# Value rows in scratch: lead and rest side by side, one row per token, in a hybrid attention and state-space layer

## The chip, the cores and the metric

The kernel runs on the 8 cores of one Trainium2 chip; every core runs the same program on its own data. The metric is the device time in microseconds (us) of the slowest core. TensorE's clock is told as the granted clock: 1.00 is 2.4 GHz, 0.50 is 1.2 GHz.

## What is computed

One layer with three token mixers side by side, for 2048 tokens of width 1024 in float32. The reference, cut to what matters here:

```python
def hybrid_layer(x, ...):
    h = rmsnorm(x, norm_g)
    proj = h @ w_in                      # all branches, gates and merge gates
    y_mla = mla_branch(cq, ckv, kpe, ...) # 8 heads, k and v from a rank-128 latent, rotary part of 32
    y_fox = fox_branch(fq, fk, fv, ff, ...) # 8 heads of 64, cumulative log forget gates
    y_s5 = s5_branch(s5u, ...)            # 32 groups, 64-dim complex state
    merged = sigmoid(m_mla) * o_mla + sigmoid(m_fox) * o_fox + sigmoid(m_s5) * o_s5
    return x + merged @ w_out

# attention, for both branches, per head and block of queries
    p = jax.nn.softmax(logits, axis=-1)
    outs.append(jnp.einsum('bhqk,bkhd->bqhd', p, v[:, :kv_end]))
```

The change concerns `v`, the values of the 8 fox heads and of the 8 latent heads.

## The kernel before

Each core owns 256 of the 2048 tokens as queries and computes keys and values for all 2048 by itself; there is no traffic between cores. Every product of float32 values is made of three: a value is split into a `lead` (rounded to float32r) and a `rest`, and rest x lead, lead x lead and lead x rest are summed. So all keys, queries and values exist twice.

Four stages follow each other: `own_side` (queries and gates of the core's own tokens), `key_side` (keys, values and the input u of the state-space part, for all tokens), `attend` (16 heads of attention, with the state-space part between), `merge`. What a stage hands on goes through scratch tensors in device memory.

`key_side` takes 16 tiles (NT) of 128 tokens (P). In tile t TensorE makes the groups l, k, v, u of the projection and, from the latent, `up` (keys and values of the latent heads). ScalarE scales and rounds (the leads), VectorE makes the rests and the norms, TensorE turns keys so that the head's dimension lies on partitions, GpSimd makes the rest of x. Line numbers in the loop: ScalarE's `lead_of_x` (L925) rounds the x of tile t+2, in the loop of tile t behind the copy of u (L997) and ahead of the copies of `up` into `kv` (L1006); it waits for the load of `key_xT` (L153). ScalarE writes the value leads at L990 (fox, `fv`) and L975, L1012 in the last tile (latent, `mv`), VectorE the rests at L1171 and L1099. L938 and L1105 are leads and rests of the turned keys `fk`, `mn`, `mp`.

All loads and stores of `key_side` stand in one queue in program order, SP's. Per tile: load x of tile t+2 (L153) and its token-major copy (L770), store fv lead and rest (L774), store u (L794), wait for mv, store mv lead and rest (L774), fk lead and rest (L799), mn (L802), mp (L805). There is one SBUF buffer for each of these outputs, so ScalarE and VectorE wait for the store of tile t-1 before they write tile t. Values are stored with VH = 66 columns a head (64 values and two columns of ones or zeros, which give the softmax's sum), as `(H, P, NT, VH)`: the store of a tile is 128 x 8 runs of 264 bytes for the lead and as many for the rest, and a head's load is 128 rows of 4224 bytes, each of lead and rest. The keys `fk` and `mn` are stored as `(H, 64, S)`, in runs of 512 bytes.

`attend` works head by head, in 6 blocks of keys. SP loads keys two heads ahead (`load_keys`, L1343) and values one head ahead (`load_values`, L1316), into three and two buffers; at the start the order is keys of head 0, values of head 0, keys of head 1, parameters, keys of head 2, values of head 1. TensorE runs `window` (L1480, scores for the running maximum), `score` and `weigh` (L1529 to L1531, probabilities times values), with pieces of the state-space part between them, whose small matrices (`toep`) also go out and back through SP's queue.

Of the kernel before, what the change touches and what calls it, by code (L numbers as in the profile page):

```python
# [33 lines left out]
S = 2048  # L34
KD = D // P
NT = S // P
# [4 lines left out]
H = 8  # L41
# [643 lines left out]
def key_side(nc, a, keep):  # L685
# [7 lines left out]
    with ExitStack() as ctx:  # L693
# [25 lines left out]
        fv_out = [m.sb(f"fv_{n}", [P, H, VH], F32R) for n in ("lead", "rest")]  # L719
        mv_out = [m.sb(f"mv_{n}", [P, H, VH], F32R) for n in ("lead", "rest")]  # L720
# [40 lines left out]
        with nc.Block() as block:  # L761
            @block.sync
            def _(sp):
# [22 lines left out]
                for t in range(NT):  # L786
# [5 lines left out]
                    store_values(t, fv_out, ("fv_lead", "fv_rest"), fv_stored)  # L792
# [3 lines left out]
                    store_values(t, mv_out, ("mv_lead", "mv_rest"), mv_stored)  # L796
# [17 lines left out]
                sp.wait_ge(fv_stored, 32 * NT)  # L814
                sp.wait_ge(mv_stored, 32 * NT)
# [3 lines left out]
            def _(pool):  # L819
# [17 lines left out]
                for out in (fv_out, mv_out):  # L837
                    for tile, value in zip(out, (1.0, 0.0)):
                        src = ones[:, 0:2].unsqueeze(1).to_broadcast([P, H, 2])
                        pool.tensor_scalar(tile[:, :, HD:], src, 0.0, value, ALU.mult, ALU.add).then_inc(consts, 1)  # L840
# [70 lines left out]
            def _(act):  # L911
# [40 lines left out]
                for t in range(NT):  # L952
# [17 lines left out]
                    else:  # L970
# [3 lines left out]
                        act.wait_ge(mv_stored, 32 * (t - 1))  # L974
                        nc.scalar.activation(mv_out[0][:, :, 0:HD], kv[:, :, NOPE:], ACT.Copy).then_inc(mv_lead, 1)  # L975
# [11 lines left out]
                    act.wait_ge(fv_stored, 32 * t)  # L987
                    if t == 0:
                        act.wait_ge(consts, 6)
                    nc.scalar.activation(fv_out[0][:, :, 0:HD], v_ps[:, :].rearrange("p (h d) -> p h d", d=HD), ACT.Copy,  # L990
# [20 lines left out]
                act.wait_ge(mv_stored, 32 * t)  # L1011
                nc.scalar.activation(mv_out[0][:, :, 0:HD], kv[:, :, NOPE:], ACT.Copy).then_inc(mv_lead, 1)  # L1012
# [4 lines left out]
            def _(dve):  # L1017
# [64 lines left out]
                def mla_key(t):  # L1082
# [6 lines left out]
                    dve.wait_ge(mv_stored, 32 * t)  # L1089
# [9 lines left out]
                    tt(mv_out[1][:, :, 0:HD], kv[:, :, NOPE:], mv_out[0][:, :, 0:HD].bitcast(F32), ALU.subtract).then_inc(mv_rest, 1)  # L1099
# [52 lines left out]
                for t in range(NT):  # L1152
# [17 lines left out]
                    dve.wait_ge(fv_stored, 32 * t)  # L1170
# [1024 lines left out]
```

## Time and profile before

| | |
|---|---|
| time before, median of 3 runs | 1266.9 us (1265.08 to 1279.57) |
| profiled execution: span of the slowest core (core 0) | 1231.2 us |
| median less that span | 35.7 us |
| spans of all 8 cores | 1201.0 to 1231.2 us |
| busy: TensorE / VectorE / ScalarE / GpSimd | 1019.7 / 649.6 / 454.4 / 287.5 us |
| moved by DMA | 172.98 MB in 150438 packets, 140 GB/s |
| start of attention's loads | 681.4 us |

The span is from the first to the last instruction of a core; the time of a run contains also what lies before and behind it. No time of the profiled execution itself was kept, so its span is set against the median of the runs. A busy share is an average over stages of different kinds, so the rows below are read by stage.

### The profile page before, as it was taken

The numbers are of one execution on the slowest core, as the hardware profiler recorded it, in microseconds if no ns is written. First come the engines' busy times: TensorE is split into PE (matmuls) and PEld (weight loads), VectorE is DVE, ScalarE is ACT, GpSimd is POOL, SyncE is SP. The second block draws the span as 40 slices with busy tenths as digits, with TensorE's granted clock in tenths as the row PEclk, the third lists the DMA queues.
The fourth block names the chain that finished last, engine by engine and source line by source line (L and its number), as shares of the span: only waits on it lengthen the run. The fifth ranks groups of instructions, "written<-read, shape, count | busy, mean of one in ns | idle before, by whom it ended". The sixth has DMA issues, their size and how long they took to land. (4 is left out here: it accounts for less than half of the span.)

```text
span 1231.2 us, 14152 instructions; the slowest of 8 cores (1201.0 to 1231.2 us)
## 1 busy us (share of the span) xinstructions
PE 1019.7 (83%) x5018; PEld 830.7 (67%) x5018; DVE 649.6 (53%) x1383; ACT 454.4 (37%) x803; POOL 287.5 (23%) x276
## 2 busy tenths in 40 slices
PE   3979865996799779877981299999999989889798
PEld 3867644785687557666770167777777878778677
DVE  3788627533333334234543233755373787987384
ACT  4466436322232223223331224242424256346441
POOL 2104713000000001001000252453233365542000
PEclk9989886998899889988995555575656688889799
DMA  6746756499889989997999842443344457552671
GB/s 213 253 151 211 220 209 196 113 122 112 141 175 102 99 163 134 116 116 137 129 92 133 201 121 73 92 101 83 92 110 110 111 127 156 160 127 54 244 282 38
DMA packets 150438, 172.98 MB, mean 140 GB/s; under 512 B 74248, under 2 KB 120720, under 8 KB 145440
## 3 DMA queue, kind: packets, MB, share of 16 engines
q1 hardware_dynamic: 146224, 157.22, 64.5%
q0 software_dynamic: 4144, 14.86, 4.1%
q8 instruction: 40, 0.66, 0.2%
q14 instruction: 30, 0.25, 0.1%
HBM read 116.67 MB, written 55.38 MB: 140 GB/s over the span
## 5 line engine op out<-in xcount | busy, mean ns | idle before, releaser
L1644 ACT ACTIVATE at_probs<-at_st 128x512 f32<-128x512 f32 (+1 forms) x96 | 50.6, 527 | 239.0 <-PE at_st L1514 127.4
L1740 DVE TENSOR_REDUCE at_chunk_max<-at_s 128x1 f32<-128x512 f32 x96 | 65.0, 690 | 128.3 <-PE at_s L1480 68.4
L824 POOL TENSOR_TENSOR ke_x_rest<-key_xT,ke_x_lead 128x1024 fp32r<-128x1024 f32 x16 | 38.5, 2404 | 385.8 <-ACT ke_x_lead L925 385.8
L1030 DVE TENSOR_SCALAR ke_stat<-ke_stat 128x1 f32<-128x1 f32 x16 | 2.4, 152 | 217.2 <-ACT ke_junk L930 217.2
L113 PE MATMUL ow_blk<-ow_w_rest,ow_x_lead 128*128 128x512 f32 (+1 forms) x176 | 73.1, 416 | 33.3 <-DVE ow_w_rest L508 33.3
L1510 PE MATMUL at_st<-at_q_rest,at_k_lead 64*128 64x128 f32 (+7 forms) x256 | 97.1, 379 | 1.5 <-DVEq L1754 1.5
L1512 PE MATMUL at_st<-at_q_lead,at_k_lead 69*128 69x128 f32 (+7 forms) x256 | 96.2, 376 | 0.0
L1480 PE MATMUL at_s<-at_k_lead,at_q_lead 69*128 69x512 f32 (+1 forms) x96 | 50.3, 575 | 42.9 <-DMA at_q_rest<-scratch_q_rest 35.6
L1529 PE MATMUL at_o<-at_p_lead,at_v_rest 128*66 128x256 f32 (+3 forms) x256 | 83.1, 333 | 3.0 <-DVE at_p_rest L1760 1.8
L1511 PE MATMUL at_st<-at_q_lead,at_k_rest 64*128 64x128 f32 (+7 forms) x256 | 85.2, 333 | 0.0
L1760 DVE TENSOR_TENSOR at_p_rest<-at_probs,at_p_lead 128x512 fp32r<-128x512 f32 (+1 forms) x96 | 75.5, 787 | 6.5 <-ACT at_p_lead L1645 5.1
L508 DVE SCALAR_TENSOR_TENSOR ow_w_rest<-ow_w_raw,gain,ow_w_lead 128x512 fp32r<-128x512 f32 (+1 forms) x88 | 62.5, 773 | 30.8 <-ACT ow_w_lead L424 30.5
L1510 PEld LDWEIGHTS at_st<-at_q_rest,at_k_lead 64*128 64x128 f32 (+1 forms) x256 | 59.8, 233 | 19.6 <-issue 10.5
L1530 PE MATMUL at_o<-at_p_rest,at_v_lead 128*66 128x256 f32 (+3 forms) x256 | 72.9, 293 | 0.0
L1531 PE MATMUL at_o<-at_p_lead,at_v_lead 128*66 128x256 f32 (+3 forms) x256 | 72.8, 293 | 0.0
L114 PE MATMUL ow_blk<-ow_w_lead,ow_x_lead 128*128 128x512 f32 (+1 forms) x176 | 71.6, 407 | 0.0
L115 PE MATMUL ow_blk<-ow_w_lead,ow_x_rest 128*128 128x512 f32 (+1 forms) x176 | 71.3, 405 | 0.0
L1512 PEld LDWEIGHTS at_st<-at_q_lead,at_k_lead 69*128 69x128 f32 (+1 forms) x256 | 59.7, 233 | 16.7 <-issue 10.4
L424 ACT ACTIVATE ow_w_lead<-ow_w_raw,gain 128x512 fp32r<-128x512 f32 (+1 forms) x88 | 55.5, 694 | 41.5 <-DMA ow_w_raw<-in_w_own 24.6
L925 ACT ACTIVATE ke_x_lead<-key_xT 128x1024 fp32r<-128x1024 f32 x16 | 16.9, 1058 | 135.0 <-DMA key_xT<-in_xT 128.1
L113 PEld LDWEIGHTS ow_blk<-ow_w_rest,ow_x_lead 128*128 128x128 f32 x176 | 36.1, 205 | 42.5 <-DVE ow_w_rest L508 20.7
L1511 PEld LDWEIGHTS at_st<-at_q_lead,at_k_rest 64*128 64x128 f32 (+1 forms) x256 | 64.3, 251 | 0.0
(402 smaller groups left out, 2821.7 us busy)
## 6 DMA issues: line engine op xcount, KB each, us to landing
ow_w_raw<-in_w_own SPq DMA_DIRECT2D x40, 512.0 KB, 5.7
me_w_raw<-in_w_mix SPq DMA_DIRECT2D x10, 1024.0 KB
key_xT<-in_xT SPq DMA_DIRECT2D x16, 512.0 KB, 7.6
ke_x_tok<-in_x SPq DMA_DIRECT2D x16, 512.0 KB
key_w<-in_w_key SPq DMA_DIRECT2D x24, 256.0 KB, 3.9
scratch_fv_lead<-ke_fv_lead SPq DMA_DIRECT2D x16, 264.0 KB, 11.4
scratch_fv_rest<-ke_fv_rest SPq DMA_DIRECT2D x16, 264.0 KB, 15.1
scratch_mv_lead<-ke_mv_lead SPq DMA_DIRECT2D x16, 264.0 KB, 6.0
```

The source lines that it names most:

```text
L113: nc.tensor.matmul(out, v[0](k), w[1](k), start=first and k == 0, stop=False)
L114: nc.tensor.matmul(out, v[0](k), w[0](k), start=False, stop=False)
L115: ins = nc.tensor.matmul(out, v[1](k), w[0](k), start=False, stop=last and k == blocks - 1)
L508: ins = v.scalar_tensor_tensor(out=w_rest[:, n % RING, k, 0:width], in0=w_raw[:, n % RING, k, 0:width], scalar=gain[:, row:row + 1], in1=w ...
L1510: nc.tensor.matmul(out, kl[0:r, ks], qr[0:r, qs], start=True, stop=False)
L1511: nc.tensor.matmul(out, kr[0:r, ks], ql[0:r, qs], start=False, stop=False)
L1512: ins = nc.tensor.matmul(out, kl[0:f, ks], ql[0:f, qs], start=False, stop=not diagonal)
L1529: nc.tensor.matmul(out, v_rest[i % 2][:, kt, :], p_lead[:, n % RING, ps], start=kt == 0, stop=False)
L1530: nc.tensor.matmul(out, v_lead[i % 2][:, kt, :], p_rest[:, n % RING, ps], start=False, stop=False)
L1531: ins = nc.tensor.matmul(out, v_lead[i % 2][:, kt, :], p_lead[:, n % RING, ps], start=False, stop=kt == NT - 1)
L1740: v.tensor_reduce(chunk_max[r, i % 2, t, w:w + 1], s_ps[use % 2][r, :], AX.X, ALU.max).then_inc(s_out, 1)
L1760: tt(p_rest[:, n % RING, 0:cols], probs[:, n % RING, 0:cols], p_lead[:, n % RING, 0:cols].bitcast(F32), ALU.subtract).then_inc(rest_ready, 1)
```

## The change

The scratch tensors `fv_lead`, `fv_rest`, `mv_lead`, `mv_rest` of shape (H, P, NT, VH) become two, `fv` and `mv`, of shape (NT, P, H, 2, VH): for every token one row of 8 x 2 x 66 floats, 4224 bytes, in which lead and rest of a head stand side by side. The SBUF tiles of `key_side` take the same form, so that the store of a tile is one DMA with one contiguous row per partition. In `attend` a head's values are one DMA into `v_both`, in runs of 2 x 66 floats, 528 bytes, 16 of them per partition; TensorE reads its lead and rest out of that tile. The semaphore counts follow (16 a tile and head instead of 32). The order of the queues and all computations stay.

```diff
-        fv_out = [m.sb(f"fv_{n}", [P, H, VH], F32R) for n in ("lead", "rest")]
-        mv_out = [m.sb(f"mv_{n}", [P, H, VH], F32R) for n in ("lead", "rest")]
+        fv_out, mv_out = (m.sb(n, [P, H, 2, VH], F32R) for n in ("fv", "mv"))
...
-                def store_values(t, out, names, stored):
-                    for src, name in zip(out, names):
-                        sp.dma_start(a[name].rearrange("h p t d -> t p h d")[t], src[:, :, :].bitcast(F32)).then_inc(stored, 16)
+                def store_values(t, src, name, stored):
+                    sp.dma_start(a[name][t], src[:, :, :, :].bitcast(F32)).then_inc(stored, 16)
...
-                        act.wait_ge(mv_stored, 32 * (t - 1))
-                        nc.scalar.activation(mv_out[0][:, :, 0:HD], kv[:, :, NOPE:], ACT.Copy).then_inc(mv_lead, 1)
+                        act.wait_ge(mv_stored, 16 * (t - 1))
+                        nc.scalar.activation(mv_out[:, :, 0, 0:HD], kv[:, :, NOPE:], ACT.Copy).then_inc(mv_lead, 1)
...
-        v_lead, v_rest = ([m.sb(f"v_{n}{b}", [P, NT, VH], F32R) for b in range(2)] for n in ("lead", "rest"))
+        v_both = [m.sb(f"v_both{b}", [P, NT, 2, VH], F32R) for b in range(2)]
...
-                    names = (("mv_lead", "mv_rest"), ("fv_lead", "fv_rest"))[x]
-                    for dst, name in zip((v_lead[i % 2], v_rest[i % 2]), names):
-                        sp.dma_start(dst[:, :, :].bitcast(F32), a[name][h]).then_inc(v_in[i % 2], 16)
+                    src = a[("mv", "fv")[x]].rearrange("t p h e d -> h p t (e d)")[h]
+                    sp.dma_start(v_both[i % 2][:, :, :, :].rearrange("p t e d -> p t (e d)").bitcast(F32), src).then_inc(v_in[i % 2], 16)
...
-                        nc.tensor.matmul(out, v_rest[i % 2][:, kt, :], p_lead[:, n % RING, ps], start=kt == 0, stop=False)
+                        nc.tensor.matmul(out, v_both[i % 2][:, kt, 1, :], p_lead[:, n % RING, ps], start=kt == 0, stop=False)
...
-                  f"fv_{part}": (H, P, NT, VH), f"mv_{part}": (H, P, NT, VH)}
+    split = {..., "fv": (NT, P, H, 2, VH), "mv": (NT, P, H, 2, VH)}
```

## Rows read from the trace of the kernel before

**Rows 1.** The page's slices: DMA share in tenths, and packets of the run.

```profile
DMA  6746756499889989997999842443344457552671
...
DMA packets 150438, 172.98 MB, mean 140 GB/s; under 512 B 74248, under 2 KB 120720, under 8 KB 145440
```

**Rows 2.** By stage: PE, PEld, DVE, ACT, POOL busy, clock, DMA share, GB/s.

```profile
229.00:603.00 374.00, 312.84 (x1508) 255.43 (x1507) 143.72 (x468) 105.98 (x222) 30.93 (x13) 0.92 0.94 129
...
603.00:681.00 78.00, 42.79 (x208) 34.56 (x206) 33.65 (x115) 21.91 (x42) 2.41 (x1) 0.79 1.10 103
...
681.00:724.00 43.00, 21.08 (x60) 13.39 (x60) 15.15 (x23) 10.70 (x12) 18.10 (x22) 0.50 0.81 207
...
724.00:1146.00 422.00, 403.50 (x2246) 333.07 (x2244) 265.11 (x471) 167.03 (x308) 168.88 (x119) 0.71 0.43 104
```

**Rows 3.** Waits in 229 to 603 us: total, times, longest.

```profile
ACT ke_x_lead L925 <- DMA key_xT<-in_xT: 128.1, 13, 16.2
```

**Rows 4.** Timeline of ScalarE: line 925 in all, then its starts.

```profile
L925 ACT ACTIVATE ke_x_lead<-key_xT x13: 1056/1060/1062, 253.8 to 602.5; 128x1024 fp32r<-128x1024 f32 x13
...
344.88 1.06 ACT L925 ACTIVATE ke_x_lead<-key_xT 128x1024 fp32r<-128x1024 f32 x1 [5.80 <-DMA key_xT<-in_xT]
...
368.55 1.06 ACT L925 ACTIVATE ke_x_lead<-key_xT 128x1024 fp32r<-128x1024 f32 x1 [6.39 <-DMA key_xT<-in_xT]
...
402.91 1.06 ACT L925 ACTIVATE ke_x_lead<-key_xT 128x1024 fp32r<-128x1024 f32 x1 [14.23 <-DMA key_xT<-in_xT]
...
435.20 1.06 ACT L925 ACTIVATE ke_x_lead<-key_xT 128x1024 fp32r<-128x1024 f32 x1 [14.07 <-DMA key_xT<-in_xT]
...
461.46 1.06 ACT L925 ACTIVATE ke_x_lead<-key_xT 128x1024 fp32r<-128x1024 f32 x1 [7.21 <-DMA key_xT<-in_xT]
...
486.28 1.06 ACT L925 ACTIVATE ke_x_lead<-key_xT 128x1024 fp32r<-128x1024 f32 x1 [7.53 <-DMA key_xT<-in_xT]
```

**Rows 5.** SP's queue in a long tile: start and length of issues.

```profile
412.70 0.36 SPq L774 DMA_DIRECT2D scratch_mv_lead<-ke_mv_lead  x1
...
425.33 1.14 SPq L153 DMA_DIRECT2D key_xT<-in_xT  x1
```

**Rows 6.** Busy time in a long tile, before and after TensorE runs dry.

```profile
396.00:408.00 12.00, 7.65 (x35) 5.86 (x34) 1.53 (x15) 3.76 (x8) 2.35 (x1) 1.00 1.30 154
...
409.00:416.00 7.00, 3.63 (x12) 2.89 (x13) 6.14 (x15) 2.99 (x7) 0.00 (x0) 0.53 0.54 47
```

**Rows 7.** DMA packets in 413:419, 446:447.4, 451.5:453.5, 422:424, 408:409, 143:146.5.

```profile
DMA packets 1966, 0.54 MB, mean 89 GB/s; under 512 B 1941, under 2 KB 1965, under 8 KB 1965
...
DMA packets 1193, 0.31 MB, mean 222 GB/s; under 512 B 1193, under 2 KB 1193, under 8 KB 1193
...
DMA packets 796, 0.41 MB, mean 206 GB/s; under 512 B 22, under 2 KB 795, under 8 KB 795
...
DMA packets 414, 0.20 MB, mean 101 GB/s; under 512 B 21, under 2 KB 414, under 8 KB 414
...
DMA packets 46, 0.06 MB, mean 61 GB/s; under 512 B 18, under 2 KB 18, under 8 KB 46
...
DMA packets 156, 1.43 MB, mean 407 GB/s; under 512 B 16, under 2 KB 16, under 8 KB 28
```

**Rows 8.** Timeline of the tail: ScalarE's waits, and attention's first load.

```profile
646.72 0.69 ACT L990 ACTIVATE ke_fv_lead<-ke_v,ke_rstd 128x512 fp32r<-128x512 f32 x1 [11.30 <-DMA scratch_fv_rest<-ke_fv_rest]
...
658.08 0.63 ACT L1012 ACTIVATE ke_mv_lead<-ke_kv 128x512 fp32r<-128x512 f32 x1 [4.72 <-DMA scratch_mv_rest<-ke_mv_rest]
...
681.42 0.52 SPq L1343 DMA_DIRECT2D at_k_lead<-scratch_fk_lead  x1
```

**Rows 9.** Start of attention: TensorE's two waits, and packets in 690:696.

```profile
693.54 0.77 PE L1480 MATMUL at_s<-at_k_lead,at_q_lead 69*128 69x512 f32 x1 [28.01 <-DMA at_q_rest<-scratch_q_rest]
...
710.74 0.80 PE L1480 MATMUL at_s<-at_k_lead,at_q_lead 69*128 69x512 f32 x1 [7.56 <-DMA at_q_rest<-scratch_q_rest]
...
DMA packets 413, 1.73 MB, mean 288 GB/s; under 512 B 63, under 2 KB 84, under 8 KB 333
```

More of the change, by code:

```diff
@@ L813, in _ @@
                 sp.wait_ge(cum_stored, 64)
-                sp.wait_ge(fv_stored, 32 * NT)
-                sp.wait_ge(mv_stored, 32 * NT)
+                sp.wait_ge(fv_stored, 16 * NT)
+                sp.wait_ge(mv_stored, 16 * NT)
                 sp.wait_ge(u_stored, 16 * NT)
@@ L837, in _ @@
                 for out in (fv_out, mv_out):
-                    for tile, value in zip(out, (1.0, 0.0)):
+                    for part, value in enumerate((1.0, 0.0)):
                         src = ones[:, 0:2].unsqueeze(1).to_broadcast([P, H, 2])
-                        pool.tensor_scalar(tile[:, :, HD:], src, 0.0, value, ALU.mult, ALU.add).then_inc(consts, 1)
+                        pool.tensor_scalar(out[:, :, part, HD:], src, 0.0, value, ALU.mult, ALU.add).then_inc(consts, 1)
                 for t in range(1, NT):
@@ L986, in _ @@
                     act.wait_ge(v_done, t + 1)
-                    act.wait_ge(fv_stored, 32 * t)
+                    act.wait_ge(fv_stored, 16 * t)
                     if t == 0:
                         act.wait_ge(consts, 6)
-                    nc.scalar.activation(fv_out[0][:, :, 0:HD], v_ps[:, :].rearrange("p (h d) -> p h d", d=HD), ACT.Copy,
+                    nc.scalar.activation(fv_out[:, :, 0, 0:HD], v_ps[:, :].rearrange("p (h d) -> p h d", d=HD), ACT.Copy,
                                          scale=scale).then_inc(v_lead, 1)
@@ L1010, in _ @@
                 nc.scalar.activation(st_m[:, 2, :], st_m[:, 1, :], ACT.Sqrt).then_inc(m_roots, 1)
-                act.wait_ge(mv_stored, 32 * t)
-                nc.scalar.activation(mv_out[0][:, :, 0:HD], kv[:, :, NOPE:], ACT.Copy).then_inc(mv_lead, 1)
+                act.wait_ge(mv_stored, 16 * t)
+                nc.scalar.activation(mv_out[:, :, 0, 0:HD], kv[:, :, NOPE:], ACT.Copy).then_inc(mv_lead, 1)
                 for part in (fox, nope, pe_):
@@ L1169, in _ @@
                     dve.wait_ge(v_lead, t + 1)
-                    dve.wait_ge(fv_stored, 32 * t)
-                    v.scalar_tensor_tensor(out=fv_out[1][:, :, 0:HD], in0=v_ps[:, :].rearrange("p (h d) -> p h d", d=HD),
-                                           scalar=rstd[:, t:t + 1], in1=fv_out[0][:, :, 0:HD].bitcast(F32),
+                    dve.wait_ge(fv_stored, 16 * t)
+                    v.scalar_tensor_tensor(out=fv_out[:, :, 1, 0:HD], in0=v_ps[:, :].rearrange("p (h d) -> p h d", d=HD),
+                                           scalar=rstd[:, t:t + 1], in1=fv_out[:, :, 0, 0:HD].bitcast(F32),
                                            op0=ALU.mult, op1=ALU.subtract).then_inc(v_out, 1)
@@ L1521, in weigh @@
                     if b == 0:
[L1522 removed]
+                        pe.wait_ge(v_in[i % 2], 16 * (i // 2 + 1))
                         if i:
@@ L1528, in weigh @@
                         ps = slice(e * width, (e + 1) * width)
-                        nc.tensor.matmul(out, v_rest[i % 2][:, kt, :], p_lead[:, n % RING, ps], start=kt == 0, stop=False)
-                        nc.tensor.matmul(out, v_lead[i % 2][:, kt, :], p_rest[:, n % RING, ps], start=False, stop=False)
-                        ins = nc.tensor.matmul(out, v_lead[i % 2][:, kt, :], p_lead[:, n % RING, ps], start=False, stop=kt == NT - 1)
+                        nc.tensor.matmul(out, v_both[i % 2][:, kt, 1, :], p_lead[:, n % RING, ps], start=kt == 0, stop=False)
+                        nc.tensor.matmul(out, v_both[i % 2][:, kt, 0, :], p_rest[:, n % RING, ps], start=False, stop=False)
+                        ins = nc.tensor.matmul(out, v_both[i % 2][:, kt, 0, :], p_lead[:, n % RING, ps], start=False, stop=kt == NT - 1)
                     ins.then_inc(weighted, 1)
```

13 lines of the change are left out of this document (6 added, 7 removed).

## The prediction

> **What bounds the kernel now.** I read the page's slices first, to find the stage in which the DMA engines and not TensorE are full. In [rows 1] the DMA digits stand at 9 from about a fifth to past half of the span, and nearly half of all packets (74248 of 150438) are under 512 bytes. The table by stage [rows 2] shows four stretches: the key stage proper (229 to 603 us, 13 tiles, DMA share 0.94, only 129 GB/s), its tail (603 to 681, share 1.10, 103 GB/s), the first loads of attention (681 to 724), and attention (724 to 1146: TensorE busy 403.5 of 422 us, DMA share 0.43). Attention is TensorE's; the key stage is where this change can act.
>
> Then I asked the chain of waits in the key stage [rows 3]: ScalarE waits 128.1 us in 13 waits at line 925 for the transfer of xT. The 13 starts of that line run from 253.8 to 602.5, so a tile takes 29.1 us on average, but the pattern (last five lines of [rows 4]) repeats every four tiles: two long periods (34.4 and 32.3 us) and two short ones (26.3 and 24.8). The same is seen at 254 to 369 and at 486 to 602, so there are six long periods of about 33.4 us and six short ones of about 24.7; the shortest of all is 23.7 us (344.88 to 368.55). The loop that closes a long period is seen in [rows 4, 5]. Line 925 runs at 402.91; behind it ScalarE and VectorE have mv ready for SP at 412.70; SP gets the issue of xT out at 425.33, behind mv, fk, mn and mp; line 925 of the next tile starts at its landing, 435.20. So from the issue of mv to the landing of xT there are 22.5 us, in which one queue works off 0.54 MB of values, 1.31 MB of keys in 512-byte pieces and 0.52 MB of xT. What lies ahead of xT in that queue sets the long period. TensorE is not the bound there: it runs dry, and the granted clock is 0.53 in 409 to 416 after 1.00 in 396 to 408 [rows 6], that is, mostly its lower level of 1.2 GHz.
>
> **The change part by part.** Stores: per tile four DMAs of 1024 packets of 264 bytes become two of 128 packets of 4224 bytes. The bytes stay: 0.54 MB for mv and 0.54 MB for fv. Only mv lies ahead of xT. fv is issued behind it, and its cover is the time in which line 925 waits and the work up to the next mv runs; if that cover were gone, ScalarE would wait at line 990 as it does in the tail, and no such wait stands in 229 to 603. The issue of two DMAs less on SP (0.36 us for mv's lead, [rows 5]) falls before the key packets are ready in part, and I count it at nothing.
>
> What does mv cost now? In a long tile 0.54 MB move in 413 to 419 at 89 GB/s, 6.0 us; in a short tile the same packets run at 222 GB/s, 2.4 us (first two lines of [rows 7]). What will it cost as 4224-byte rows? The trace has no such store. From above: one with 10752-byte rows (`par`) ran beside little else at 407 GB/s (last line of [rows 7]), so 1.3 us. From below: the 2048-byte rows of u in a long tile come to 61 GB/s, so 8.9 us, a loss of 2.9 us a tile. I take the first row scaled by what a long tile does to small packets (89/222 of 407 GB/s, 163 GB/s): 3.3 us, a gain of 2.7 us. I lean to that end because u's 61 GB/s is the last of a queue that is running out (46 packets in a microsecond), not a full one.
>
> A second effect is wanted too. The 512-byte key packets run at 206 GB/s in a short tile and 101 in a long one (third and fourth line of [rows 7]): 1.31 MB take 6.4 or 13.0 us. Something in memory is the limit in long tiles, and the value packets are part of the load on it. If they were its whole cause, 6.6 us more would come back; I take a quarter, 1.7 us. Together 4.4 us in each of six long periods: 26 us. In the six short periods xT is also awaited ([rows 4], 5.8 to 7.5 us before it), but the shortest one seen is only 1 us under their mean; I take 0.5 us each, 3 us.
>
> At this point a rule can be weighed. The two rows at full queue say that 264-byte packets at 222 GB/s are no slower than 512-byte ones at 206. The Trainium skill, page "DMA: Bandwidth & Descriptors", section Specifications, has 512 bytes as the least size for line rate, with a read-modify-write below it; the trace does not show that step between these two sizes. By the page's rate per engine (some 27 GiB/s, sixteen engines) mv would take an estimated 1.2 us, and the sum would gain some 13 us more over the six long tiles.
>
> The tail. For the last two tiles ScalarE waits 11.30 us at line 990 for the store of fv of the tile before, and 4.72 us at line 1012 for mv [rows 8]. These are direct waits for value stores. With values at about half the time but the key packets as before, I take 5 us of the first and 3 of the second. Behind them four value DMAs (1.08 MB) and the last keys drain until the first load of attention at 681.42; 1.08 MB at 89 against 163 GB/s is 5.5 us, of which some runs beside the last computations, so 4 us. Tail: 12 us (bounds: 0, and 25 if both waits and 9 us of draining go).
>
> Loads: two DMAs of 128 packets of 4224 bytes become one of 2048 packets of 528 bytes. In attention a head takes some 28 us (from 693.54 to 1146 by 16), and the DMA engines are busy 0.43 of it, some 12 us [rows 2]; values are issued a head ahead. Now 1.08 MB of them move at 288 GB/s, 3.8 us [rows 9]; in small packets at 206 GB/s 5.2 us, at the slow 101 GB/s 10.7 us. Even the latter leaves the share near 0.7, so the cover holds; it would be gone from some 20 us a load. Behind the issue on SP stand the stores and loads of the Toeplitz blocks, which TensorE needs five blocks later. Only at the start of attention is a load on the path: load_keys(1) is queued behind load_values(0), and TensorE waits for it 7.56 us, ended at 710.74 [rows 9]. I take 1.5 us of loss there (bounds 0 and 7). The Trainium skill, same page, section "How a descriptor splits into AXI transactions", speaks against this part: a run that doesn't start on a 256-byte boundary costs extra beats, up to 25 against 17 for about this size. As an estimate that makes 3.8 us into 5.7, and changes the total by half a microsecond.
>
> The wider tiles in SBUF leave every instruction of ScalarE, VectorE and TensorE at the same element counts: nothing. Semaphore counts halve with the DMAs: nothing. The first window (28.01 us of TensorE idle until 693.54) waits for keys of head 0, which are not behind values: nothing.
>
> Sum: 26 + 3 + 12 - 1.5 = 39.5 us. The profiled execution has a span of 1231.2 us, 35.7 under the median of 1266.9; that difference is taken as constant. 1231.2 - 39.5 = 1191.7, and with 35.7 about 1227 us.
>
> **The rivals.** (a) Bytes, not packets. In favour: 264 bytes run as fast as 512, and the 2048-byte rows of u no faster in long tiles. Against: `par` at 407 GB/s. Then the stores cost what they did, the start of attention loses 1.5 us, and the time is 1268.
> (b) The value stores are what makes a tile long. In favour: from 413 on mv is slow before any key packet of its tile has moved. Against: key packets are slow too, and every fourth tile's values run at 222 GB/s. Then long periods fall to 24.7 (6 x 8.7 = 52 us), short ones to 23.7 (6 us), the tail gives 25: 83 - 1.5 = 81.5, so 1185 us. The shortest period is the floor here; what is late next is TensorE.
> (c) Slower: 4224-byte rows go at the rate of u, 61 GB/s, while memory is slow. It decides wherever that rate is under the 89 GB/s of today. 2.9 us in six long tiles and in four value stores of the tail are 29 us, the start 1.5: 1297 us.
> (d) The change doesn't do what it says: the rows are cut into 264-byte packets all the same. Then the stores are as now: about 1268.
>
> **How the numbers follow.** Forecast 0.55, (a) 0.20, (b) 0.17, (c) 0.05, (d) 0.03. Two per cent, which is what a measurement of this kernel can tell from no change, is 25 us: below 1241.6 or above 1292.2. The forecast's own range is 1205 to 1247 (3.5 us added to or taken off each long tile), so a tenth of its chance lies within two per cent. Faster: 0.49 + 0.17 = 0.66. Same: 0.06 + 0.20 + 0.03 = 0.29. Slower: 0.05. The range from 1187 to 1264 leaves out the better part of (c), half of (b) and part of (a).
>
> **What would show it.** Packets of the whole run fall to 150438 - 69632 + 36864, about 117700, or (d) holds. In the tile pattern of line 925 the long periods should be near 29 us with mv's DMA landing in some 5 us; near 25 means (b), unchanged (a), near 36 (c). The waits at lines 990 and 1012 in the tail should be about halved. TensorE's wait at the start of attention should grow by no more than 2 us. I'm wrong if the long periods come from the key stores alone, if a slower part of attention eats the gain, or if the slowest core changes for reasons of its own clock.

## The result, and the profile after

| | before | changed |
|---|---|---|
| median, us | 1273.24 (4 runs, 1265.08 to 1288.67) | 1137.11 (4 runs, 1133.69 to 1143.58) |
| profiled execution, span of the slowest core | 1231.2 (core 0) | 1132.6 (core 6) |
| own time of the profiled execution | not kept | 1134.3 |
| DMA packets | 150438 | 116902 |

The ratio is 0.8935, with a 95% interval of 0.8862 to 0.9008: the kernel became faster by 10.7%, where 3.1% was forecast. Between the medians lie 136 us against a forecast of 39.5, more than three times as much, and 1137 us is below the lower end of the range, 1187. Ratios are of undisturbed executions alone, so beside medians that are of all of them a ratio can be a little off the quotient.

The page's slices first, the clock that was granted to TensorE and the DMA share in tenths, then the packets of the run, as in [rows 1]:

```profile
PEclk9988997799999999999965556855765968989899
DMA  7858494736455544465358524434533765561961
DMA packets 116902, 172.98 MB, mean 153 GB/s; under 512 B 7944, under 2 KB 87184, under 8 KB 111904
```

The bytes are the same to the last digit shown and packets fell as counted, to 116902, so the change does what it says. The block of nines in the DMA digits is gone: the same stage now stands at 3 to 6, and TensorE's clock at 9 in its place.

The table by stage of the changed kernel (PE, PEld, DVE, ACT, POOL busy, clock, DMA share, GB/s), against [rows 2]. The stretches are the key stage, its tail, the first loads of attention, and attention:

```profile
229.00:532.00 303.00, 297.57 (x1523) 247.69 (x1523) 143.73 (x468) 105.94 (x222) 31.25 (x13) 1.00 0.51 159
532.00:590.00 58.00, 42.93 (x212) 34.85 (x210) 33.56 (x115) 22.30 (x42) 2.41 (x1) 0.88 0.44 149
590.00:634.00 44.00, 21.89 (x62) 13.88 (x62) 16.49 (x24) 10.69 (x12) 18.03 (x22) 0.50 0.85 199
634.00:1047.00 413.00, 393.00 (x2243) 324.64 (x2242) 263.74 (x470) 167.01 (x308) 168.06 (x119) 0.73 0.48 106
```

TensorE was busy 312.8 of 374 us in the key stage before and is now busy 297.6 of 303. It does the same work, at a clock of 1.00 instead of 0.92, with hardly a gap. The bound has passed from memory to TensorE.

The wait of ScalarE for xT in that stage (total, times, longest), against 128.1 us in [rows 3], and line 923, which is line 925 of before: all its executions, then three in a row (start, length, wait ahead of it), against [rows 4].

```profile
ACT ke_x_lead L923 <- DMA key_xT<-in_xT: 59.6, 12, 6.4
```

```profile
L923 ACT ACTIVATE ke_x_lead<-key_xT x16: 1040/1059/1061, 189.4 to 532.4; 128x1024 fp32r<-128x1024 f32 x16
...
371.78 1.06 ACT L923 ACTIVATE ke_x_lead<-key_xT 128x1024 fp32r<-128x1024 f32 x1 [5.56 <-DMA key_xT<-in_xT]
394.82 1.06 ACT L923 ACTIVATE ke_x_lead<-key_xT 128x1024 fp32r<-128x1024 f32 x1 [5.75 <-DMA key_xT<-in_xT]
417.76 1.06 ACT L923 ACTIVATE ke_x_lead<-key_xT 128x1024 fp32r<-128x1024 f32 x1 [5.64 <-DMA key_xT<-in_xT]
```

The first and last start of this one line give the length of the key stage in any kernel: here 532.4 - 189.4 = 343.0 us for 15 periods, 22.9 each, in place of 28.0. I use that measure throughout. The pattern of four is gone, all periods are 23 us. The wait of 5.6 us is still there, but it costs nothing now, since TensorE has work through it.

SP's queue in one tile (start and length of issues) against [rows 5], and the packets in 382.5:384, the store of mv, and in 384:385.5, keys, against [rows 7]:

```profile
381.57 0.32 SPq L772 DMA_DIRECT2D scratch_mv<-ke_mv  x1
...
389.89 0.49 SPq L153 DMA_DIRECT2D key_xT<-in_xT  x1
```

```profile
DMA packets 209, 0.52 MB, mean 348 GB/s; under 512 B 16, under 2 KB 95, under 8 KB 209
...
DMA packets 856, 0.43 MB, mean 287 GB/s; under 512 B 16, under 2 KB 856, under 8 KB 856
```

mv now moves at 348 GB/s, and the 512-byte key packets, which the change doesn't touch, at 287; before they had 206 at best and 101 in a long tile. From the issue of mv to the landing of xT (394.82) there are 13.3 us, before 22.5.

The tail and the start of attention, against [rows 8, 9]. ScalarE writes fv and the last mv with no wait ahead of either, where it waited 11.30 and 4.72 us. TensorE's two waits at the start of attention are 19.43 and 8.12 us, before 28.01 and 7.56. The first begins in the tail and is shorter because the tail is: from the first load of attention (590.24, before 681.42) to its end there are 11.9 us, before 12.1.

```profile
565.21 0.67 ACT L988 ACTIVATE ke_fv<-ke_v,ke_rstd 128x512 fp32r<-128x512 f32 x1
...
575.07 0.61 ACT L1010 ACTIVATE ke_mv<-ke_kv 128x512 fp32r<-128x512 f32 x1
```

```profile
602.16 0.77 PE L1477 MATMUL at_s<-at_k_lead,at_q_lead 69*128 69x512 f32 x1 [19.43 <-DMA at_q_rest<-scratch_q_rest]
619.93 0.80 PE L1477 MATMUL at_s<-at_k_lead,at_q_lead 69*128 69x512 f32 x1 [8.12 <-DMA at_q_rest<-scratch_q_rest]
```

Set against each other, the slowest cores of the two profiles differ by 98.6 us: 77.5 in the key stage (420.5 to 343.0), 21.1 in the tail up to the first load of attention (78.9 to 57.8), 7.3 in attention (465.3 to 458.0), less 7.4 because this core begins its key stage later (182.0 to 189.4). The stages of all eight cores say the same: the key stage was 415 to 424 and is 343 to 348; the tail was 74 to 80 and is 58. Attention overlaps: 437 to 466, and 425 to 458; in a second profile of the changed kernel (f0 below) it is 428 to 473, so its 7.3 us are no gain that these runs show. The medians differ by 136 us, not 98.6; that is taken up with the last runs.

### The profile page after: what moved, and what is told of

The parts are those of the page before. It is cut to its first block and busy times, and to the rows that moved or that the text cites. A ratio compares the mean times of both kernels' runs of the same rounds, so it can differ in the third digit from the quotient of the medians.

```text
span 1132.6 us, 14104 instructions; the slowest of 8 cores (1093.6 to 1132.6 us)
## 1 busy us (share of the span) xinstructions
PE 989.9 (87%) x5018; PEld 810.1 (72%) x5018; DVE 652.0 (58%) x1383; ACT 454.6 (40%) x803; POOL 284.1 (25%) x276
## 2 busy tenths in 40 slices
DMA packets 116902, 172.98 MB, mean 153 GB/s; under 512 B 7944, under 2 KB 87184, under 8 KB 111904
## 5 line engine op out<-in xcount | busy, mean ns | idle before, releaser
L1526 PE MATMUL at_o<-at_p_lead,at_v_both 128*66 128x256 f32 (+3 forms) x256 | 82.0, 330 | 3.0 <-DVE at_p_rest L1757 1.8
L1757 DVE TENSOR_TENSOR at_p_rest<-at_probs,at_p_lead 128x512 fp32r<-128x512 f32 (+1 forms) x96 | 79.5, 829 | 6.5 <-ACT at_p_lead L1642 5.1
L1527 PE MATMUL at_o<-at_p_rest,at_v_both 128*66 128x256 f32 (+3 forms) x256 | 71.5, 288 | 0.0
L1528 PE MATMUL at_o<-at_p_lead,at_v_both 128*66 128x256 f32 (+3 forms) x256 | 71.3, 288 | 0.0
L1509 PEld LDWEIGHTS at_st<-at_q_lead,at_k_lead 69*128 69x128 f32 (+1 forms) x256 | 58.5, 228 | 16.1 <-issue 9.9
L113 PE MATMUL ke_k<-ke_w_rest,ke_x_lead 128*128 128x512 f32 x128 | 52.1, 407 | 4.9 <-DVE ke_w_rest L1023 4.9
```

What stands on the lines that cost most here:

```text
L113: nc.tensor.matmul(out, v[0](k), w[1](k), start=first and k == 0, stop=False)
L1509: ins = nc.tensor.matmul(out, kl[0:f, ks], ql[0:f, qs], start=False, stop=not diagonal)
L1526: nc.tensor.matmul(out, v_both[i % 2][:, kt, 1, :], p_lead[:, n % RING, ps], start=kt == 0, stop=False)
L1527: nc.tensor.matmul(out, v_both[i % 2][:, kt, 0, :], p_rest[:, n % RING, ps], start=False, stop=False)
L1528: ins = nc.tensor.matmul(out, v_both[i % 2][:, kt, 0, :], p_lead[:, n % RING, ps], start=False, stop=kt == NT - 1)
L1757: tt(p_rest[:, n % RING, 0:cols], probs[:, n % RING, 0:cols], p_lead[:, n % RING, 0:cols].bitcast(F32), ALU.subtract).then_inc(rest_ready, 1)
```

## The experiments

All kernels were timed against the kernel before on the same chip. "Key stage" is first to last start of the line that rounds x, over all cores; broken ends are explained below the fourth.

| kernel | value packets | broken ends a tile | time, us | ratio, 95% interval | key stage, us | tail, us |
|---|---|---|---|---|---|---|
| changed (first chip) | 4224 B | 0 | 1137.1 | 0.8935 (0.8862 to 0.9008) | 343 to 348 | 58 |
| f0 changed again | 4224 B | 0 | 1147.4 | 0.9043 (0.8949 to 0.9138) | 345 to 348 | 58 |
| e3 scattered | 256 B | 0 | 1138.4 | 0.9229 (0.9130 to 0.9329) | 343 to 347 | 58 |
| f3 whole | 288 B | 0 | 1150.5 | 0.9094 (0.9008 to 0.9180) | 346 to 352 | 58 |
| e2 scattered | 528 B | 2048 | 1147.4 | 0.9173 (0.9047 to 0.9299) | 343 to 348 | 58 |
| e5 only mv new | 4224 and 264 B | 2048, 4096 | 1154.7 | 0.9349 (0.9275 to 0.9424) | 346 to 359 | 58 to 60 |
| e6 only fv new | 264 and 4224 B | 2048, 4096 | 1224.5 | 0.9683 (0.9612 to 0.9754) | 420 to 433 | 63 to 69 |
| f1 start on 32 | 264 B | 4096 | 1198.0 | 0.9458 (0.9368 to 0.9547) | 382 to 392 | 65 to 72 |
| e1 dense rows | 264 B | 6144 | 1214.2 | 0.9839 (0.9697 to 0.9982) | 388 to 412 | 66 to 78 |
| before | 264 B | 4096, 8192 | | 1 | 415 to 424 | 74 to 80 |
| g1 start off by 16 | 264 B | 8192 | 1349.6 | 1.0680 (1.0586 to 1.0773) | 506 to 523 | 91 to 101 |
| f2 start off by 8 | 264 B | 8192 | 1375.5 | 1.0859 (1.0760 to 1.0958) | 526 to 534 | 94 to 106 |

The kernel before had a median of 1236.2 us on the chip of e1, e2, e3 and e5, 1270.0 on that of f0 to f3, 1260.3 on that of g1 and e6. Within one chip it varied too (1260.5 to 1288.9 us on that of f0 to f3). So ratios of different chips aren't the same thing; stages and ratios are read together.

**First question: is it the size of the packets, their number, or where they go?** The prediction held that fewer and larger packets help. But the change alters four things at once: the size of a packet (264 to 4224 bytes), the number, where in scratch it goes (before, neighbours of one tile lay 4224 bytes and more apart, now they lie side by side), and, as it turned out, how it lies in memory.

e1 keeps the dense rows of the changed kernel and cuts each store again into pieces of 264 bytes:

```diff
-                    sp.dma_start(a[name][t], src[:, :, :, :].bitcast(F32)).then_inc(stored, 16)
+                    for e in range(2):
+                        sp.dma_start(a[name][t][:, :, e, :], src[:, :, e, :].bitcast(F32)).then_inc(stored, 16)
```

> The changed kernel, but each value store is cut in two again, lead and rest by themselves: 1024 packets of 264 bytes each, into the same dense rows of 4224 bytes per token. So number, size and alignment of the packets are those of before, only their places lie side by side. Theory S (packets under 512 bytes slow the memory): slow tiles come back, about 1265 us. Theory L (packets that begin or end inside a 64-byte line do it): also about 1265 us. Theory C (the scatter does it, every packet into another 4 KB stretch): packets of 27 ns for 512-byte keys stay, about 1140 us. Theory N (the mere number of packets): about 1265 us.

1214.21 us, ratio 0.9839, with an interval that all but reaches 1. Nearly all of the gain is gone, so the place alone (dense or scattered) is not it. The period of line 924 is on the slowest core nearly the same in every tile (starts with the wait ahead):

```profile
313.20 1.06 ACT L924 ACTIVATE ke_x_lead<-key_xT 128x1024 fp32r<-128x1024 f32 x1 [10.19 <-DMA key_xT<-in_xT]
340.65 1.06 ACT L924 ACTIVATE ke_x_lead<-key_xT 128x1024 fp32r<-128x1024 f32 x1 [7.89 <-DMA key_xT<-in_xT]
368.55 1.06 ACT L924 ACTIVATE ke_x_lead<-key_xT 128x1024 fp32r<-128x1024 f32 x1 [10.60 <-DMA key_xT<-in_xT]
397.04 1.06 ACT L924 ACTIVATE ke_x_lead<-key_xT 128x1024 fp32r<-128x1024 f32 x1 [9.29 <-DMA key_xT<-in_xT]
```

27.5, 27.9, 28.5 us: no pattern of four any more (on core 1 the periods vary from 24 to 30 us, but not by fours either), with packets of the very size of before. Whatever makes two tiles of four long has to do with the address of a packet within `(H, P, NT, VH)`.

e2 puts lead and rest of a head side by side, 528 bytes, but head by head as before:

```diff
-                    sp.dma_start(a[name][t], src[:, :, :, :].bitcast(F32)).then_inc(stored, 16)
+                    sp.dma_start(a[name].rearrange("h p t e d -> t p h (e d)")[t], src[:, :, :, :].rearrange("p h e d -> p h (e d)").bitcast(F32)).then_inc(stored, 16)
...
-    split = {..., "fv": (NT, P, H, 2, VH), "mv": (NT, P, H, 2, VH)}
+    split = {..., "fv": (H, P, NT, 2, VH), "mv": (H, P, NT, 2, VH)}
```

> The changed kernel, with lead and rest side by side, but the scratch tensor head-major as before, (H, P, NT, 2, VH): a store is 1024 packets of 528 bytes, each into another row of 8448 bytes; a load is 128 rows of 8448 bytes. Theory S (under 512 bytes): about 1140 us. Theory L (528 is 8.25 lines of 64 bytes, so every packet begins or ends inside one): still slow, between 1200 and 1265 us, as half as many broken ends are left. Theory C (scatter): the same, 1200 to 1265 us. Theory N: half of the loss, about 1200 us.

1147.37 us, ratio 0.9173, key stage 343 to 348: scattered packets of 528 bytes do all that the 4224-byte rows do. With scatter as the cause, or broken pieces of 64 bytes, 1200 to 1265 us were expected, so neither of the two holds in that form.

e3 is the kernel before, with 1024 packets a store as before, scattered as before, but with 256 bytes in each: the two columns of ones and zeros are not stored, they are set in attention's buffers once.

```diff
-                        sp.dma_start(a[name].rearrange("h p t d -> t p h d")[t], src[:, :, :].bitcast(F32)).then_inc(stored, 16)
+                        sp.dma_start(a[name].rearrange("h p t d -> t p h d")[t], src[:, :, 0:HD].bitcast(F32)).then_inc(stored, 16)
...
-                  f"fv_{part}": (H, P, NT, VH), f"mv_{part}": (H, P, NT, VH)}
+                  f"fv_{part}": (H, P, NT, HD), f"mv_{part}": (H, P, NT, HD)}
```

> The kernel before, but the two columns of ones and zeros are not stored with the values; they are set once in attention's own tiles. Scratch is (H, P, NT, 64): as many packets as before, just as scattered, of 256 bytes, each on a 256-byte boundary; a head's loads become 2048 packets of 256 bytes each for lead and rest. Theory S (under 512 bytes) and theory N (number): still about 1260 us, and the 512-byte key packets still at 50 to 100 ns. Theory C (scatter): about 1260 us. Theory L (broken 64-byte lines): about 1145 us, key packets at 27 ns.

1138.38 us, ratio 0.9229. The packets of the run and the whole of line 925 in this kernel:

```profile
DMA packets 211878, 171.93 MB, mean 151 GB/s; under 512 B 139784, under 2 KB 186256, under 8 KB 206880
```

```profile
L925 ACT ACTIVATE ke_x_lead<-key_xT x16: 1040/1060/1062, 186.3 to 529.3; 128x1024 fp32r<-128x1024 f32 x16
```

More small packets than before (139784 under 512 bytes, since loads come in them too; before 74248), 3% fewer bytes in a value store, and a key stage of 343.0 us. Neither the size nor the number of packets is the cause. What is left is how the packet lies. It is the address in device memory and not that in SBUF: e3 keeps the SBUF tiles of before, in which every head begins 264 bytes behind the last.

**The broken ends.** Take device memory in aligned pieces of 32 bytes, and count how many ends of a store's packet fill such a piece only in part. In `(H, P, NT, VH)` the packet of tile t begins at 264 t past a multiple of 32 (a row of 16 tiles is 4224 = 132 x 32 bytes), that is, 8 t mod 32. For t = 0 mod 4 it begins on a boundary and ends 8 bytes past one; for t = 3 it begins 24 past and ends on one: one broken end. For t = 1 and 2 both ends are broken. With 4096 packets of values in a tile that makes 4096 broken ends in two tiles of four and 8192 in the other two, which is the pattern of [rows 4]. The phase fits too: the mv that is issued at 412.70 [rows 5] is that of tile 6, which is 2 mod 4, and it stands ahead of the xT that ends the long period from 402.91 to 435.20; the two short periods behind it are closed by tiles 7 and 8. In e1 the pieces lie at 264 (2 h + e), the same in all tiles, 1.5 broken ends on average. In e2 every packet has one, but there are half as many packets. In e3 and in the changed kernel there is none.

This was found after these runs, so it had to be tested by itself. f1, f2, f3 and g1 keep 264 or 288 bytes, the number of packets and the scatter, and give each packet a pitch of 288 bytes = 9 x 32, so that no two packets share a piece. They differ only in where the packet starts.

```diff
 f1, start on a boundary, one broken end:
-                  f"fv_{part}": (H, P, NT, VH), f"mv_{part}": (H, P, NT, VH)}
+                  f"fv_{part}": (H, P, NT, 72), f"mv_{part}": (H, P, NT, 72)}
...
-                        sp.dma_start(a[name].rearrange("h p t d -> t p h d")[t], src[:, :, :].bitcast(F32)).then_inc(stored, 16)
+                        sp.dma_start(a[name].rearrange("h p t d -> t p h d")[t][:, :, 0:66], src[:, :, :].bitcast(F32)).then_inc(stored, 16)
 f2, the same 8 bytes further on, two broken ends:
+                        sp.dma_start(a[name].rearrange("h p t d -> t p h d")[t][:, :, 2:68], src[:, :, :].bitcast(F32)).then_inc(stored, 16)
 f3, SBUF tiles of 72 columns (mv alike), the store line as before, so that all 288 bytes are stored, none:
-        fv_out = [m.sb(f"fv_{n}", [P, H, VH], F32R) for n in ("lead", "rest")]
+        fv_out = [m.sb(f"fv_{n}", [P, H, 72], F32R) for n in ("lead", "rest")]
```

> The kernel before, in which only the pitch of the value rows in scratch goes from 264 to 288 bytes: as many packets of 264 bytes, just as scattered, but each begins on a 32-byte boundary and ends 8 bytes into a granule of 32. (Loads become 2048 packets of 264 bytes.) Theory G (what costs is a granule of 32 bytes that a packet only partly fills; 264 t modulo 32 has period four, and tiles 0 and 3 of each four have one such end per packet, tiles 1 and 2 have two): every tile is like the short ones of before, none near 33 us; first to last start of x_lead about 370 us against some 420, the whole 50 us or so under the kernel before. Theory L64 (granule of 64 bytes): more broken ends than one per packet in every second tile, so an alternation with period two. Theory S (under 512 bytes): as before.

> The same as f1_start_on_32, shifted by 8 bytes: every packet of 264 bytes begins 8 and ends 16 bytes into a granule of 32, so all have two broken ends. Number, size, scatter and loads are those of f1_start_on_32. Theory G: every tile is like the long ones of before, 31 to 35 us, no short ones; x_lead from first to last about 490 us, and the whole slower than before by 40 to 70 us. Theory S or the number of packets: no difference between this and f1_start_on_32.

> The same pitch of 288 bytes, but each packet fills it: 288 bytes, nine whole granules of 32 bytes, which in every second tile begin and end in the middle of 64 bytes. As many packets as before, more bytes. Theory G: tiles of about 23 us, key packets of 27 ns and u at 84 ns, the time of the changed kernel within 2%. Theory L64 (granule of 64): every second tile slow, a time between those of f1_start_on_32 and f2_start_off_8.

> The changed kernel itself once more, to have its ratio on the chip of the other three: about 0.90 of the kernel before, tiles of 22.8 us.

f1 1197.96 us, f2 1375.47, f3 1150.5, the changed kernel on the same chip 1147.37. Line 925 in f1 and then in f2, slowest core of each:

```profile
360.13 1.06 ACT L925 ACTIVATE ke_x_lead<-key_xT 128x1024 fp32r<-128x1024 f32 x1 [9.01 <-DMA key_xT<-in_xT]
386.79 1.06 ACT L925 ACTIVATE ke_x_lead<-key_xT 128x1024 fp32r<-128x1024 f32 x1 [6.72 <-DMA key_xT<-in_xT]
412.82 1.06 ACT L925 ACTIVATE ke_x_lead<-key_xT 128x1024 fp32r<-128x1024 f32 x1 [8.74 <-DMA key_xT<-in_xT]
439.67 1.06 ACT L925 ACTIVATE ke_x_lead<-key_xT 128x1024 fp32r<-128x1024 f32 x1 [8.01 <-DMA key_xT<-in_xT]
```

```profile
333.93 1.06 ACT L925 ACTIVATE ke_x_lead<-key_xT 128x1024 fp32r<-128x1024 f32 x1 [13.45 <-DMA key_xT<-in_xT]
374.68 1.06 ACT L925 ACTIVATE ke_x_lead<-key_xT 128x1024 fp32r<-128x1024 f32 x1 [20.84 <-DMA key_xT<-in_xT]
409.65 1.06 ACT L925 ACTIVATE ke_x_lead<-key_xT 128x1024 fp32r<-128x1024 f32 x1 [15.16 <-DMA key_xT<-in_xT]
447.26 1.06 ACT L925 ACTIVATE ke_x_lead<-key_xT 128x1024 fp32r<-128x1024 f32 x1 [18.14 <-DMA key_xT<-in_xT]
```

f1 has a short tile every time (26.7, 26.0, 26.9 us; the short ones of before on that chip are 25.1 to 27.5, h1 below), f2 a long one every time (40.8, 35.0, 37.6). The long tiles can be had in all tiles or in none by moving a packet 8 bytes. The order is the expected one; the size is not: f2 was expected 40 to 70 us slower than before, with tiles of 31 to 35 us, and is 105 us slower, with tiles of 34 to 42. The packets of a mv store: in f1 (371:374), in f2 (345.5:352) and in f3 (353.5:355):

```profile
DMA packets 1769, 0.46 MB, mean 155 GB/s; under 512 B 1759, under 2 KB 1769, under 8 KB 1769
```

```profile
DMA packets 1530, 0.40 MB, mean 62 GB/s; under 512 B 1524, under 2 KB 1530, under 8 KB 1530
```

```profile
DMA packets 1265, 0.36 MB, mean 240 GB/s; under 512 B 1265, under 2 KB 1265, under 8 KB 1265
```

f1 and f2 also settle the other reading, that neighbours sharing a piece get in each other's way: nothing is shared in them, and the cost is there. f3 differs from f1 in the layout of the SBUF tiles too, but e3 is free of the cost with the old tiles, so what f3 takes away is the broken end.

g1 is f2 with the start 16 bytes past a boundary instead of 8, which would be a clean start if the pieces were of 16 bytes.

```diff
-                        sp.dma_start(a[name].rearrange("h p t d -> t p h d")[t][:, :, 2:68], src[:, :, :].bitcast(F32)).then_inc(stored, 16)
+                        sp.dma_start(a[name].rearrange("h p t d -> t p h d")[t][:, :, 4:70], src[:, :, :].bitcast(F32)).then_inc(stored, 16)
```

> f1_start_on_32 shifted by 16 bytes instead of 8: every packet of 264 bytes begins 16 and ends 24 bytes into a granule of 32. If the granule is 32 bytes, both ends are broken, as in f2_start_off_8: about 1.09 of the kernel before, x_lead from first to last about 530 us. If it is 16 bytes, the start is whole and only the end broken, as in f1_start_on_32: about 0.95, 385 us.

1349.58 us, ratio 1.0680, key stage 506 to 523 us: as f2, not as f1. A start at 16 costs like one at 8, so pieces of 16 bytes are out. That they are 32 and not 64 follows from f3: at a pitch of 288 bytes every second packet starts in the middle of a 64-byte piece, and f3's key stage (346 to 352 us) is that of the changed kernel (345 to 348) within 5 us.

**Second question: which of the two stores?** e5 takes the new form for mv alone, e6 for fv alone; the other is left as before. The core of e5 (e6 is its mirror image):

```diff
-        fv_out, mv_out = (m.sb(n, [P, H, 2, VH], F32R) for n in ("fv", "mv"))
+        mv_out = m.sb("mv", [P, H, 2, VH], F32R)
+        fv_pair = [m.sb(f"fv_{n}", [P, H, VH], F32R) for n in ("lead", "rest")]
```

> Only the values of the latent heads (mv) take the new form; fox values (fv) are stored and loaded as before. The prediction's own reading was that only mv lies ahead of the transfer of xT and fv costs nothing outside the tail: by it nearly all of the gain, within 15 us of the changed kernel, about 1150 us. The rival, that both spoil the memory for everything that follows: about half of the gain, 1190 to 1230 us, with long tiles left whose key packets are slow right behind fv.

> The mirror of e5_mv_new_fv_old: the fox values take the new form, those of the latent heads, which lie ahead of the transfer of xT in SP's queue, stay as before. If the number of broken ends in all is what counts (2048 or 4096 a tile, as in e5_mv_new_fv_old), about 0.93 of the kernel before, x_lead from first to last 345 to 360 us. If the place in the queue counts, as the prediction held, distinctly slower than e5: 0.95 to 0.99, and over 370 us.

e5 1154.7 us, ratio 0.9349; e6 1224.47, ratio 0.9683. The line that rounds x in e5, four starts, and then its whole and three starts in e6:

```profile
330.05 1.06 ACT L928 ACTIVATE ke_x_lead<-key_xT 128x1024 fp32r<-128x1024 f32 x1 [5.52 <-DMA key_xT<-in_xT]
354.18 1.06 ACT L928 ACTIVATE ke_x_lead<-key_xT 128x1024 fp32r<-128x1024 f32 x1 [6.83 <-DMA key_xT<-in_xT]
383.57 1.06 ACT L928 ACTIVATE ke_x_lead<-key_xT 128x1024 fp32r<-128x1024 f32 x1 [9.88 <-DMA key_xT<-in_xT]
406.49 1.06 ACT L928 ACTIVATE ke_x_lead<-key_xT 128x1024 fp32r<-128x1024 f32 x1 [2.74 <-DMA key_xT<-in_xT]
```

```profile
L928 ACT ACTIVATE ke_x_lead<-key_xT x16: 1041/1060/1062, 179.8 to 607.8; 128x1024 fp32r<-128x1024 f32 x16
...
369.02 1.06 ACT L928 ACTIVATE ke_x_lead<-key_xT 128x1024 fp32r<-128x1024 f32 x1 [9.54 <-DMA key_xT<-in_xT]
402.32 1.06 ACT L928 ACTIVATE ke_x_lead<-key_xT 128x1024 fp32r<-128x1024 f32 x1 [13.55 <-DMA key_xT<-in_xT]
434.23 1.06 ACT L928 ACTIVATE ke_x_lead<-key_xT 128x1024 fp32r<-128x1024 f32 x1 [13.31 <-DMA key_xT<-in_xT]
```

Both kernels send the same number of broken ends, and the place in the queue decides what they cost. mv stands ahead of the keys and xT: left as it was (e6), the stage is 428.0 us and has its pattern of four (33.3 and 31.9 us here, then 26.7 and 26.8). fv stands behind xT: left as it was (e5), it costs the stage 3 to 11 us against the changed kernel, one tile of 29.4 us among tiles of 22.9 to 24.1. In the same chip's terms, mv alone brings 6.5% and everything (e3) 7.7%. fv alone (e6) brings 3.2% on a chip on which the kernel before took 1260.3 us; how much of that lies in the key stage is open, as no profile of the kernel before was taken there.

**Third question: where are the other 37 us?** The prediction set 35.7 us "outside the span". In every profiled execution with a time of its own the time is 1.7 to 2.1 us above the span (1134.3 and 1132.6 above; 1195.93 and 1194.2 in f1). So the first profile of the kernel before must have been of an execution shorter than those timed. It was run twice more, unchanged:

> The kernel before, unchanged, with a profile whose own time is known. Its first profile has a span of 1231.2 us and no time of its own; the runs it was set against have a median of 1266.9. In the nine profiled executions of other kernels the time is 1.7 us over the span, so the 35.7 us between 1231.2 and 1266.9 should not lie outside the span. Theory, granules that stores fill in part: the part of the time that differs from execution to execution is the key stage, where memory is what is waited for. If this execution takes 1255 us or more, first to last start of line 925 should be above the 415 to 424 us of the first profile on its slowest core (440 or so), with the same pattern of four, and attention within its 437 to 466. Rival, TensorE's clock: the key stage is 415 to 424 as before, and attention with a lower granted clock is longer. If the time comes out near 1233, the run says nothing on this, and only own time less span is learned.

> The kernel before once more, with its profile and one time, for the same question, since the run before this one fell on a chip where the kernel takes some 1236 us. Theory, partly filled granules: if this execution takes 1255 us or more, the key stage on the slowest core is well above 424 us and attention is within 437 to 466. Rival, TensorE's clock: the key stage is within 415 to 424 and attention is longer. Near 1236 it tells neither.

The first came to 1239.09 us, with 1236.64 for the kernel before beside it (a ratio of 1.0086, 1.0022 to 1.0149, between a kernel and itself, which is a measure of what the other intervals leave out); its profiled execution took 1224.88 us with a key stage of 414 to 420: as expected, no answer. The second took 1282.55 us on the chip of f0 to f3. Line 925 there, on the slowest core, in all and in one pattern:

```profile
L925 ACT ACTIVATE ke_x_lead<-key_xT x16: 1042/1060/1062, 185.7 to 639.0; 128x1024 fp32r<-128x1024 f32 x16
...
361.41 1.06 ACT L925 ACTIVATE ke_x_lead<-key_xT 128x1024 fp32r<-128x1024 f32 x1 [10.18 <-DMA key_xT<-in_xT]
388.89 1.06 ACT L925 ACTIVATE ke_x_lead<-key_xT 128x1024 fp32r<-128x1024 f32 x1 [7.76 <-DMA key_xT<-in_xT]
425.88 1.06 ACT L925 ACTIVATE ke_x_lead<-key_xT 128x1024 fp32r<-128x1024 f32 x1 [16.90 <-DMA key_xT<-in_xT]
462.90 1.06 ACT L925 ACTIVATE ke_x_lead<-key_xT 128x1024 fp32r<-128x1024 f32 x1 [18.53 <-DMA key_xT<-in_xT]
```

Its key stage is 453.3 us (445 to 475 over the cores, not 415 to 424), its tail 83 to 90 instead of 74 to 80, its attention 432 to 469 as ever. The short tile is 27.5 us, the long ones 37.0 and 37.0. So the rival (a lower clock in attention) is out for this execution, which is 49.7 us longer than the first profile's with 1.7 us put to it: 32.8 us of that lie in the key stage and 11.4 in its tail, the parts that wait for broken ends. That the missing 37 us lay there too is inferred from this one execution on another chip, not measured. The changed kernel doesn't have them: 345 to 348 us in the key stage on that same chip.

## Why the prediction was wrong

**Right.** The stage was the right one: attention shows no gain beyond what cores and executions differ by. The loop that closes a long period, mv to xT on SP's queue, was the right loop, and e5 and e6 show it: with mv in the new form the stage is 346 to 359 us, with fv alone 420 to 433, in its old pattern of four. So was the tail's mechanism: both waits are gone, not halved. Packets came out at 116902 for "about 117700". The load's 528-byte runs cost nothing that can be seen: from the first load of attention to the end of TensorE's second wait there are 29.7 us, before 29.3, and that wait grew by 0.56 us where 1.5 was taken. The estimate that the Trainium skill's section "How a descriptor splits into AXI transactions" (page "DMA: Bandwidth & Descriptors") gave, two more microseconds for such a load, is not shown by that row: the second wait grew by less.

**The step that failed: "I take a quarter, 1.7 us".** The second effect, what value packets do to the transfers queued with them, was worth all of it and more. 6.6 us stood there for the case that the value packets are the whole cause of slow keys, and they are: 512-byte packets run at 287 GB/s after the change, faster than the 206 of a short tile before, so that 1.31 MB of keys take an estimated 4.6 us where they took 13.0. mv's store at 348 GB/s takes 1.6 us (0.54 MB) where 3.3 was taken. The two together are worth more than the 10.5 us (33.4 - 22.9) by which long tiles became shorter, against 4.4 forecast; TensorE, which is now the bound, cuts the rest off. In the profile of before there was a way to see it: the pattern of four itself. Neither bytes nor packets nor engines differ between tile 1 and tile 3; a cause that leaves half the tiles alone must be something that depends on t mod 4, and only an address does. Rival (b) named the right cause, with a chance of 0.17, and against it I set "every fourth tile's values run at 222 GB/s". That is no argument against it: that row is of tile 7, one of those with one broken end a packet.

**The floor.** The shortest period seen, 23.7 us, was taken as the floor. Short tiles have 4096 broken ends and are not free of the cost; f1, where all tiles are of that kind, has 26.5 us on its slowest core from the fourth period on, and where there is none the period is 22.9, TensorE's own at a clock of 1.00. Short tiles gave 24.7 - 22.9 = 1.8 us each, not 0.5. Even (b), 1185 us, was 48 too long for that reason and the next but one.

**The tail** gave 21.1 us where 12 was taken and 25 was the bound; the reason is the same.

**"fv is issued behind it ... nothing".** Nearly so: e5 puts it at 3 to 11 us of the stage.

**"35.7 us ... taken as constant".** It was no constant. Only 1.7 us lie outside a span, and by h1 the other 34 were a longer key stage and tail in the timed executions. The forecast would have had to scale its gain to the executions timed: the profiled one shows 98.6 us of gain, the medians 136.

**The rule weighed.** The sum by the Trainium skill's least size for line rate ("DMA: Bandwidth & Descriptors", section Specifications, with a read-modify-write below 512 bytes) would have been 13 us further on, so nearer, but e3 and f3 show that the size is not what is at work here: 256 and 288 bytes go as well as 4224 when they fill their pieces, 264 don't. The nearer rule is one that the Trainium skill has for the buffers of collectives: its page "Collectives: The Full Stack", section "Rules for kernel authors", has them 32-byte aligned, to prevent a read-modify-write in the hardware. The runs agree with its 32 bytes (f1 against f2 and g1), and show that the end of a packet counts as well as its start (f1 against e3 and f3). Whether memory reads, merges and writes back is not shown by anything here; what is shown is the cost.

**Left open.** Why the same broken ends cost more on one chip or in one execution than in another (1236, 1260, 1270 and 1283 us for the same kernel), and why two broken ends cost far more than twice one (from the fourth period on, f1's slowest core is 3.6 us over TensorE's period, f2's 14.6). In f2 the DMA share of the stage is 1.09 (240 to 700 us), in f1 0.93, so its queue is full throughout; that this is the reason is not shown. No version was found that beats the changed kernel: wherever broken ends are gone or few (e2 still has 2048 a tile), the key stage stands at 343 to 352 us, which is TensorE's. To gain there one would have to take work off TensorE.

## What to carry to other kernels

Before the size of a DMA's packets, look at where each begins and ends: for stores to device memory make pitch, start and length multiples of 32 bytes, be it by padding (66 columns to 72 was worth 9%, with more bytes). When a period repeats every so many tiles and nothing in the program does, compute the addresses modulo small powers of two. And when a transfer is slow, ask what it does to the others in the queue before pricing it by itself; take a median and a profile as two executions until their own times are at hand.

## What the runs showed of the hardware

- A store's packets in device memory cost by the 32-byte pieces that they fill in part. 4096 packets of 264 bytes a tile: one such end each, 26.5 us a tile (f1, slowest core, from the fourth period on); two, 37.5 (f2); none (288 bytes, f3), 23.1, about the time of TensorE.
- The cost falls on the other transfers of the queue too. The 512-byte packets of the keys, which no kernel here changes, ran at 101 GB/s in a long tile of before, 206 in a short one, and at 287 in the changed kernel. The median time from issue to landing of `fk` lead (256 KB in 512-byte packets) was 10.2 us before, 3.1 changed, 16.1 in f2, 3.9 in f3; that of `u` (256 KB in 2048-byte packets) 13.9, 6.8, 19.6, 7.9. These times contain what is queued ahead, value stores above all.
- 256-byte packets that fill their pieces, scattered over rows 4096 bytes and more apart, store at no added cost to the stage (343.0 us, e3).
- In this kernel a long wait for memory costs TensorE's clock too. In a long tile it runs dry and has 0.53 behind it [rows 6]; in the changed kernel it has 1.00 through the whole stage.
